# The token-wise tail of the second block in two halves of 256 tokens, the second half's stages placed among the expert pairs

## The chip, the cores and the metric

The kernel runs on one NeuronCore of a Trainium2 chip (trn2). The metric is the device time of one execution in microseconds (us), as the median of several runs; one more execution was recorded by the hardware profiler, and all rows below come from it.

## What is computed

Two transformer blocks on 512 tokens of width 1024, in fp32. The first block (attention and a feed-forward part) is not touched. The second block projects the normed tokens into twelve parts, runs two recurrences over the sequence and then a part that treats each token by itself; this part is called the tail here. Cut to what matters, in the reference's order:

```python
o_a = _gated_delta_rule(qa, ka, va, beta, log_alpha)
o_a = _rmsnorm(o_a, a_onorm[l]) * jax.nn.silu(a_gate)
y_a = o_a @ w_branch_a[l]
o_b = _hgrn2_recurrence(qb, 1.0 - f_gate, ib, jnp.log(f_gate))
o_b = _rmsnorm(o_b, b_onorm[l]) * jax.nn.sigmoid(b_gate)
y_b = o_b @ w_branch_b[l]
mix = jax.nn.sigmoid(g_a) * y_a + jax.nn.sigmoid(g_b) * y_b
x = x + mix @ w_out[l]
h2 = _rmsnorm(x, norm2[l])
x = x + _peer(h2, w_pq[l], sub_keys[l], expert_u[l], expert_v[l])
return _rmsnorm(x, final_norm)
```

`_peer` makes 2048 query columns from h2 (8 heads, two halves of 128), scores them against 128 keys each, takes the best 16 pairs of every head, and so has 128 experts for every token. For each of them it needs the dot product of the token with a row of `expert_u`, an exact Gelu, a gate, and the gated sum of rows of `expert_v`.

## The kernel before

**Weights.** All projections read one stream of weight chunks of 128 output columns (512 KB each), in the order of the list `STREAM`. SP loads them into a ring of four buffers; each load waits until PE is done with the chunk four places before (semaphore `chunk_done`). For fp32 accuracy a product is made of three matmuls: of each chunk ACT makes a rounded upper part `w_hi` (`upper`, L1266, two buffers), and POOL (`lower`, L2539) or DVE (L2079, `query_weight_low` L2497) the rest, the low part, by a subtraction into the ring's second name `ring_r`. `take` waits for the low part, `three` (L528 to L530) issues high by high, high by low and low by high. The operand on the other side is split in the same way. With 8 blocks of the inner dimension a chunk is 24 matmuls, 512 tokens wide.

**The order.** In the second block PE runs a_q, a_k, a_v, the delta rule, then a_gate, branch_a and g_a (8 chunks each, `project`), then b_f, b_q, b_i and the HGRN2 recurrence, then b_gate, branch_b, g_b, out2 and five of the 16 query chunks (pq). `gates_of` and `copies_of` on ACT and a loop on DVE take the results out of PSUM; `meet` and `through` are points at which engines wait for each other. Then come the experts.

**Experts.** There are 4 tiles of 128 tokens, 128 experts for each tile, worked off in 256 pairs. For one expert POOL gathers 128 rows of 8 KB, a u row and a v row for each token, with an indirect DMA (`gather`, L2576; 1 MB). It may start when PE has used the buffer it goes into (semaphore `v_used`); there are 8 buffers in the first 88 gathers and 10 after. DVE makes the dot products (L2515, waits for the gather), ACT the Gelu (L1870), the gated coefficient (L1876) and a diagonal matrix of it (L1880), and PE adds diagonal by v rows to the sum in PSUM (L1220 in the first token tile, L1242 in the later ones: two 512-wide matmuls for each expert, each an fp32 matmul in two passes on the array, so 8 passes a pair). Between pairs PE makes the other 11 query chunks (`query_half`, two halves each, under the first 37 pairs) and the key scores (`key_scores`, L1121), and DVE the top-16 lists of the coming pieces (`best`, L2415 to L2472, in 12 steps). Each engine's program is written out pair by pair; a step that waits holds up all that is behind it on its engine.

Of the kernel before, what the change touches and what calls it, by code (L numbers as in the profile page):

```python
# [61 lines left out]
UV = 10  # L62
ROWS = 8
# [29 lines left out]
CONV0, CONV1 = FIRST_OF["a_q"], FIRST_OF["a_gate"]  # L93
# [22 lines left out]
def build(nc, xT, weights, params, beta_alpha_w, consts, toeplitz, sinks, keys, final_norm, experts, out):  # L116

    with ExitStack() as ctx:
# [35 lines left out]
        hi2, low2 = second_names(("hi2_r", at_n, DT, SEQ), ("low2_r", at_arena + 7 * DT * SEQ, DT, SEQ))  # L154
        ff_lo, ff_hi = second_names(("ff_lo", at_arena + DT * L, FT, SEQ), ("ff_hi", at_arena + DT * L + FT * SEQ, FT, SEQ))
        QUERY_W = 4
        at_query_w = ROWS * 2 * D + 2 * PH * NKEYS + PH * SEQ
        query_w_r, = second_names(("query_w_r", at_arena + at_query_w, QUERY_W * DT, P))
        query_w_r = query_w_r[:, :, :].rearrange("p (c k) m -> p c k m", k=DT)
# [38 lines left out]
        query_w = region(at_query_w, QUERY_W * DT, P).rearrange("p (c k) m -> p c k m", k=DT)  # L198
# [68 lines left out]
        query_w_in = sem("query_w_in")  # L267
# [5 lines left out]
        query_low = sem("query_low")  # L273
# [47 lines left out]
            "dots", "gelu", "coef", "gates_set", "diag", "v_used", "y_ready", "y_act", "y_out", "stored")}  # L321
        uv_in = [sem(f"uv_in{i}") for i in range(UV)]
        uv_first = [sem(f"uv_first{i}") for i in range(8)]

        OFF_RING = FIRST_OF["pq"] + RING

        def home(n):

            if OFF_RING <= n < OFF_RING + QUERY_W:
                c = n - OFF_RING  # L330
                return query_w[:, c], query_w_r[:, c], query_w_in, 16 * (c + 1)
            p = n if n < OFF_RING else n - QUERY_W
            return ring[:, p % RING], ring_r[:, p % RING], chunk_in[p % RING], 16 * (p // RING + 1)
# [40 lines left out]

        uv = region(0, ROWS, 2 * D)
        at = ROWS * 2 * D
        sk = region(at, 2 * PH, NKEYS); at += 2 * PH * NKEYS
        qpk = region(at, 2 * PH, SEQ); at += 2 * PH * SEQ
        spare = region(at, 2 * D); at += 2 * D
        diag = region(at, UV, P); at += UV * P  # L380
# [4 lines left out]
        pair_sum = con[:, CONST["flip"][0]:CONST["level"][0]].rearrange("p (a b) -> p a b", b=TOPK * TOPK)  # L385
# [6 lines left out]
        gates = region(at, TT, PAIRS); at += TT * PAIRS  # L392
        assert at <= 8 * slot, at

        h2tok = [gtmp[:, :, :].rearrange("p a b -> p (a b)")[:, 0:D]]
        h2tok += [ring[:, i, :, :].rearrange("p a b -> p (a b)") for i in range(1, TT)]

        level_at = CONST["level"][0]
        first_rows = [uv[:, 0, :], uv[:, 1, :], uv[:, 2, :], uv[:, 3, :], con[:, level_at:level_at + 2 * D], spare]
        first_rows += [flat_h[:, 0:2 * D], flat_h[:, 2 * D:4 * D]]  # L400
        rows_of = [uv[:, i, :] for i in (4, 5, 6, 7, 0, 1, 2, 3)] + first_rows[4:6]
        UV0 = len(first_rows)
        assert CONST["iota16"][0] >= level_at + 2 * D

        EARLY = 5
        CHUNK_AT = [(0, 1), (3, 4), (5, 6), (8, 10), (12, 13), (15, 17), (18, 20), (22, 24), (27, 29), (31, 33), (35, 37)]
        HALF_AT = {CHUNK_AT[h // 2][h % 2]: h for h in range(2 * (16 - EARLY))}
        LOWER_AT = {CHUNK_AT[c][1] + 2: EARLY + c + PAIR for c in range(16 - EARLY - PAIR)}
        LOWER_AT[0] = EARLY + 1
        BY_DVE = FIRST_OF["pq"] + EARLY - 1  # L410
        SCORES_AT = {7: 2, 21: 3, 38: 4, 46: 5, 56: 6}
        TOKENS_AT = {39: 1, 40: 2, 41: 3}
        SWITCH = 88
        STEPS = 12
        TOP_AT = {}
        for _p, _first, _pairs in ((1, 0, 5), (2, 8, 5), (3, 22, 7), (4, 39, 7), (5, 47, 9), (6, 57, 7)):
            for _i in range(STEPS):
                _slot = _i * 2 * _pairs // STEPS
                TOP_AT.setdefault((_first + _slot // 2, _slot % 2), []).append((_p, _i))
        for n in range(PARTS, NPARTS - 2):  # L420
            for _after, _steps in ((2, (0, 1, 2)), (5, (3, 4, 5)), (8, (6, 7, 8)), (11, (9,)), (14, (10, 11))):
                TOP_AT[n * PART // 2 + _after, 1] = [(n + 3, _i) for _i in _steps]
        GATE_AT = {pair: _p for (pair, _), _steps in TOP_AT.items() for _p, _i in _steps if _i == 8}


        def piece(p):

            n = max(0, p - 1)
            heads = slice(p, p + 1) if p < 2 else slice(0, 2)
            bank = (6, 5)[p] if p < 2 else 6 + n % 2  # L430
            return n // PARTS, n % PARTS, heads, range(2 * heads.start, 2 * heads.stop), bank
# [3 lines left out]
        def buffer(e):  # L435

            n = e - SWITCH
            return (e % UV0, first_rows[e % UV0]) if e < SWITCH else (n % UV, rows_of[n % UV])

# [15 lines left out]
        outb, squares = (w_hi_f[:, i, :, :].rearrange("p a b -> p (a b)") for i in range(2))  # L455
# [8 lines left out]
        def _(sp):  # L464
# [3 lines left out]
            rounds = (OFF_RING - RING) // RING  # L468
# [6 lines left out]
            sp.wait_ge(chunk_done, FIRST_OF["out2"] + 1)  # L475
            for n in range(OFF_RING, OFF_RING + QUERY_W):
                sp.dma_start(home(n)[0], weights[n].rearrange("p (k m) -> p k m", m=P)).then_inc(query_w_in, 16)
            for n in range(RING + rounds * RING, CHUNKS):
                if OFF_RING <= n < OFF_RING + QUERY_W:
                    continue  # L480
                before = n - RING if n < OFF_RING or n >= OFF_RING + QUERY_W + RING else n - RING - QUERY_W
                sp.wait_ge(chunk_done, before + 1)
                sp.dma_start(home(n)[0], weights[n].rearrange("p (k m) -> p k m", m=P)).then_inc(home(n)[2], 16)
            sp.wait_ge(s["v_used"], SWITCH)
            sp.dma_start(h_all[:, :, META:L], h_rest.ap()).then_inc(h_moved, 16)
            for t in range(TT - 1):
# [10 lines left out]
        def _(pe):  # L497
# [7 lines left out]
            def take():  # L505
# [6 lines left out]
                elif n >= BY_DVE:  # L512
# [737 lines left out]
        def _(act):  # L1250
# [453 lines left out]
            def gates_of(name, func, full=None, hi=None, roots=None):  # L1704


                for n in range(8 + (full is not None)):
# [3 lines left out]
                    if n == 8:  # L1711
                        break
# [1018 lines left out]
```

## Time and profile before

| | us |
|---|---|
| median of 3 runs (lowest to highest) | 2975.89 (2974.45 to 2976.42) |
| span of the profiled execution | 2976.9 |
| PE busy, share of the span | 2631.3, 88% |
| DVE busy | 1695.2, 57% |
| ACT busy | 1116.7, 38% |
| POOL busy | 1021.0, 34% |
| a_gate to the end of g_a (1087.80 to 1221.57) | 133.77 |
| b_gate to the end of out2 (1454.11 to 1632.62) | 178.51 |
| pq to the first gather (1632.62 to 1656.42) | 23.80 |
| first gather to the end | 1320.5 |

The stretches were found from PE's timeline: each begins with the first matmul of its stage. A row of a stretch gives its start and end, its length, then for PE, PEld, DVE, ACT and POOL in this order the busy time with the count of instructions, then PE's granted clock as a share of full speed, the share of time for which the 16 DMA engines were busy, and GB/s. PE's matmuls are pipelined, so rows of neighbouring matmuls overlap and their pace is read from start to start. PEld is PE's loading of weights into the array. A row of a timeline gives start, duration, engine and line, and in brackets the idle time before it and who ended it.

### The profile page before, as it was taken

The page shows a single profiled execution, that of the slowest core. Times are in us where ns is not written, and L with a number is a line of the kernel's source. Part 1 is how long each engine was busy: PE and PEld are TensorE (multiplying, and loading weights), DVE is VectorE, ACT ScalarE, POOL GpSimd, SP SyncE. Part 2 cuts the span into 40 slices and gives each one's busy share as a digit, 9 for nine tenths or more (in the row PEclk, how much of TensorE's full clock was granted, in tenths as well). Part 3 has the DMA queues.
Part 4 walks back from the last instruction along what each step waited for, and adds up shares of the span by engine and source line. Part 5 has one row for each costly group of instructions (what it writes and reads, how often), then busy time and mean ns, then how long its engine had stood idle before and what let it go on. Part 6 is the DMA issues. An engine that isn't in the chain of part 4 may idle for free.

```text
span 2976.9 us, 31626 instructions
## 1 busy us (share of the span) xinstructions
PE 2631.3 (88%) x11146; PEld 1761.3 (59%) x11146; DVE 1695.2 (57%) x3199; ACT 1116.7 (38%) x2564; POOL 1021.0 (34%) x702
## 2 busy tenths in 40 slices
PE   7998999998998999999999999877777777777776
PEld 6776688885778978889788655333333333333322
DVE  2176444414686432459426677776666666666644
ACT  3255422223576353345634333333222322232222
POOL 3210344442000014443144444444443444444332
PEclk9998999999999999999999999999999999999999
DMA  4111233233320013321234899999999999999997
GB/s 149 52 36 43 72 98 99 92 106 122 134 85 8 2 57 94 97 78 43 92 96 134 347 408 419 419 421 422 422 421 421 421 422 418 419 420 417 411 422 324
DMA packets 118970, 682.02 MB, mean 229 GB/s; under 512 B 16360, under 2 KB 17832, under 8 KB 52400
## 3 DMA queue, kind: packets, MB, share of 16 engines
q0 software_dynamic: 73728, 536.90, 43.5%
q1 hardware_dynamic: 32720, 116.93, 12.5%
q10 hardware_dynamic: 12384, 26.38, 2.5%
q8 instruction: 82, 1.34, 0.2%
q14 instruction: 56, 0.46, 0.0%
HBM read 671.71 MB, written 8.45 MB: 228 GB/s over the span
## 4 chain that ended last, share of the span: by engine, by line
PE 56%; DMA 25%; DVE 10%; ACT 4%; issue 4%; POOL 1%; ACTq 0%; DVEq 0%; PEldq 0%; PEld 0%; POOLq 0%
DMA arena<-in_experts,arena 25%; PE ps L528 12%; PE ps L530 12%; PE ps L529 12%; PE ps L1242 5%; PE ps L1220 4%; DVE arena L2515 3%; PE ps L911 1%; PE ps L682 1%; PE ps L950 1%; ACT coef L1876 1%; PE ps L712 1%; PE ps L1068 1%; PE ps L928 1%; PE ps L822 1%
## 5 line engine op out<-in xcount | busy, mean ns | idle before, releaser
L1242 PE MATMUL ps<-arena 128*128 128x512 f32 x1384 | 659.3, 621 | 178.1 <-ACT arena L1880 177.9
L2539 POOL TENSOR_TENSOR ring_r<-ring,w_hi 128x1024 fp32r<-128x1024 f32 x171 | 416.6, 2437 | 1126.6 <-ACT w_hi L1266 1009.8
L2576 POOL DMA_INDIRECT arena<-in_experts,arena x437 | 477.1, 1092 | 596.4 <-PE ps L1242 451.7
L2515 DVE SCALAR_TENSOR_TENSOR arena<-arena,ring 128x1024 f32<-128x1024 f32 x346 | 420.8, 1225 | 314.8 <-DMA arena<-in_experts,arena 314.0
L1242 PEld LDWEIGHTS ps<-arena 128*128 128x128 f32 x1384 | 261.8, 197 | 563.5 <-ACT arena L1880 286.3
L528 PE MATMUL ps<-hi_r,w_hi 128*128 128x512 f32 x1120 | 452.5, 404 | 18.6 <-DVE low_r L2040 6.8
L530 PE MATMUL ps<-hi_r,ring_r 128*128 128x512 f32 x1088 | 425.9, 391 | 0.0
L1870 ACT ACTIVATE hgel<-hdot 128x2 f32<-128x2 f32 (+1 forms) x257 | 52.1, 203 | 793.4 <-DVE arena L2515 767.8
L529 PE MATMUL ps<-slot_r,w_hi 128*128 128x512 f32 x896 | 349.5, 390 | 0.0
L1266 ACT ACTIVATE w_hi<-ring 128x1024 fp32r<-128x1024 f32 x171 | 180.7, 1057 | 433.9 <-PE ps L530 427.6
L528 PEld LDWEIGHTS ps<-hi_r,w_hi 128*128 128x128 f32 x1120 | 211.8, 189 | 76.9 <-issue 26.6
L530 PEld LDWEIGHTS ps<-hi_r,ring_r 128*128 128x128 f32 x1088 | 205.6, 189 | 43.8
L1220 PE MATMUL ps<-arena 128*128 128x512 f32 x364 | 172.1, 615 | 29.0 <-ACT arena L1880 29.0
L529 PEld LDWEIGHTS ps<-slot_r,w_hi 128*128 128x128 f32 x896 | 168.7, 188 | 39.9 <-issue 6.5
L1880 ACT ACTIVATE arena<-con,coef 128x128 f32<-128x128 f32 x512 | 173.6, 386 | 0.1
L2515 DVE SCALAR_TENSOR_TENSOR arena<-arena,gtmp 128x1024 f32<-128x1024 f32 x91 | 111.2, 1224 | 61.5 <-DMA arena<-in_experts,arena 60.6
L1220 PEld LDWEIGHTS ps<-arena 128*128 128x128 f32 x364 | 69.7, 196 | 117.8 <-issue 75.8
L529 PE MATMUL ps<-low_r,w_hi 128*128 128x512 f32 x352 | 137.7, 391 | 0.0
L1876 ACT ACTIVATE coef<-arena,hgel 128x1 f32<-128x1 f32 x512 | 123.0, 287 | 8.6
L1242 PE MATMUL ps<-con,arena 128*128 128x512 f32 x152 | 78.2, 638 | 41.7 <-ACT arena L1880 41.6
L1488 ACT ACTIVATE w_hi<-ring 128x1024 fp32r<-128x1024 f32 x40 | 42.5, 1062 | 164.2 <-PE ps L530 164.2
L2576 POOL DMA_INDIRECT con<-in_experts,arena x53 | 55.6, 1050 | 113.5 <-PE ps L1242 79.1
(386 smaller groups left out, 4256.7 us busy)
## 6 DMA issues: line engine op xcount, KB each, us to landing
ring<-in_weights SPq DMA_DIRECT2D x211, 512.0 KB, 3.6
arena<-in_experts,arena POOLq DMA_INDIRECT x437, 17.7
h_rest<-h_all ACTq DMA_DIRECT2D x2, 2048.0 KB, 8.6
arena<-decay_rows ACTq DMA_DIRECT2D x2, 2048.0 KB, 14.0
arena<-low_rest ACTq DMA_DIRECT2D x2, 2048.0 KB, 10.4
h_all<-in_xT ACTq DMA_DIRECT2D x2, 1056.0 KB, 6.4
h_all<-in_xT ACTq DMA_DIRECT2D x1, 2048.0 KB, 7.6
low_rest<-slot_r ACTq DMA_DIRECT2D x1, 2048.0 KB, 7.5
```

Source lines behind the costliest of these rows:

```text
L528: mm(out, x[0], y[0], start=start, stop=False)
L529: mm(out, x[0], y[1], start=False, stop=False)
L530: return mm(out, x[1], y[0], start=False, stop=stop)
L1220: last = mm(ps[:, half, :], diag[:, at, :], rows_[:, D + half * 512:D + half * 512 + 512], start=e == 0, stop=False)
L1242: last = mm(ps[:, yb + half, :], diag[:, at, :], rows_[:, D + half * 512:D + half * 512 + 512], start=e % PAIRS == 0, stop=e == TT * PAIRS ...
L1266: fn(w_hi[:, n % PAIR], raw, ACT.Copy).then_inc(hi_ready, 1)
L1870: fn(hgel[:, g:g + n], hdot[:, g:g + n], ACT.Gelu).then_inc(s["gelu"], 1)
L1876: fn(coef[:, g + j:g + j + 1], gates[:, t, col:col + 1], ACT.Copy, scale=hgel[:, g + j:g + j + 1]).then_inc(s["coef"], 1)
L1880: fn(diag[:, g + j, :], ident, ACT.Copy, scale=coef[:, g + j:g + j + 1]).then_inc(s["diag"], 1)
L2515: last = v.scalar_tensor_tensor(rows_[:, 0:D], rows_[:, 0:D], 1.0, h2tok[t], ALU.mult, ALU.mult, accum_out=hdot[:, at:at + 1])
L2539: g_.tensor_tensor(low, raw, w_hi[:, n % PAIR].bitcast(F32), ALU.subtract).then_inc(w_ready, 1)
L2576: g_.indirect_dma_start(rows, None, experts, bass.IndirectOffsetOnAxis(ap=idxu[:, t, col:col + 1], axis=0)).then_inc(landed, 16)
```

## The change

The tail's stages get an order of their own in the stream: b_f, b_q and b_i now follow a_q, a_k and a_v, and behind them stand a_gate, g_a, branch_a, b_gate, g_b, branch_b, out2 and pq, 72 chunks. PE runs them twice, each time over 256 tokens (24 matmuls of 256 columns a chunk); SP loads these 72 chunks a second time.

- *First half* (`STRAIGHT`): 56 chunks up to out2 and two query chunks in one go, then key scores and the transposes of the tokens, six more query chunks, then the expert pairs. The other eight query chunks stand at pairs 0, 1, 3, 4, 6, 7, 9 and 10.
- *Second half* (`STEPS`, `STEP_PAIR`): the 56 chunks up to out2 and four query chunks are spread over pairs 12 to 110, in the pattern of two chunks to three pairs (12, 13, 15, 16, 18, ...), with gaps without a chunk at 84 to 88 and 101 to 104. The last 12 query chunks stand at every second pair from 114 to 136. At such a pair PE runs the chunk first, then the pair's two experts.
- *Low parts* of the tail's weights: in the first half DVE makes them (`tail_lows_to`), four query chunks apart; in the second half POOL, one chunk ahead, behind the two gathers of the pair.
- *Gates*: Sigmoid and Silu become 0.5 (1 + tanh(x/2)), made by ACT's Tanh (`tail_taken`), with the rest of it in DVE's operations (`tail_mix`). The upper and low part of the operands follow two and three steps later (`tail_upper`, `tail_lower`). Two PSUM banks alternate (`tail_bank`); `bank_given_back` is PE's wait for them.
- *Room*: the experts have 8 buffers throughout, the query weights have only the ring, the tokens' rows, gates and diagonals lie in other places; the first block's result is read back from memory by halves; five of the 18 meeting points are gone.

```diff
-UV = 10
-ROWS = 8
+UV = 8
...
-          ("a_q", 8), ("a_k", 8), ("a_v", 8), ("a_gate", 8), ("branch_a", 8), ("g_a", 8),
-          ("b_f", 8), ("b_q", 8), ("b_i", 8), ("b_gate", 8), ("branch_b", 8), ("g_b", 8),
-          ("out2", 8), ("pq", 16)]
+          ("a_q", 8), ("a_k", 8), ("a_v", 8), ("b_f", 8), ("b_q", 8), ("b_i", 8),
+          ("a_gate", 8), ("g_a", 8), ("branch_a", 8), ("b_gate", 8), ("g_b", 8), ("branch_b", 8), ("out2", 8), ("pq", 16)]
...
+SECOND = FIRST_OF["a_gate"]
+TAIL = CHUNKS - SECOND
+POSITIONS = CHUNKS + TAIL
+HW = SEQ // 2
...
+        def tail_bank(tile):
+
+            return ps[:, 4 + position(tile) % 2, 0:HW]
...
+        EARLY = 8
+        POOL_LOW0 = position((0, PQ, 2))
+        POOL_LOW1 = position((0, PQ, 6))
+        POOL_LOW2 = position((1, 0, 0))
...
+        STRAIGHT = [(0, stage, n) for stage in range(OUT2) for n in range(8)] + [None]
+        STRAIGHT += [(0, OUT2, n) for n in range(8)] + [None] + [(0, PQ, n) for n in range(2)]
+        STEPS = [(0, PQ, n) for n in range(EARLY, 2 * PH)]
+        STEP_PAIR = [0, 1, 3, 4, 6, 7, 9, 10]
+        SECOND_STEPS = [(1, stage, n) for stage in range(OUT2) for n in range(8)] + [None] * 3
+        SECOND_STEPS += [(1, OUT2, n) for n in range(8)] + [None] * 3 + [(1, PQ, n) for n in range(4)]
+        B0, B1 = 12, 112
+        STEP_PAIR += [B0 + k * (B1 - B0) // len(SECOND_STEPS) for k in range(len(SECOND_STEPS))]
+        STEPS += SECOND_STEPS
+        LAST_H = STEP_PAIR[STEPS.index((1, OUT2, 7)) + 3]
+        STEPS += [(1, PQ, n) for n in range(4, 2 * PH)] + [None] * 3
+        STEP_PAIR += [114 + 2 * n for n in range(2 * PH - 4 + 3)]
+        AT_PAIR = {}
+        for _j, _pair in enumerate(STEP_PAIR):
+            AT_PAIR.setdefault(_pair, []).append(_j)
...
+                elif POOL_LOW0 <= n < POOL_LOW1:
+                    pe.wait_ge(w_ready, VLOW0 - (CONV1 - CONV0) + n - POOL_LOW0 + 1)
+                elif n >= POOL_LOW2:
+                    pe.wait_ge(w_ready, VLOW0 - (CONV1 - CONV0) + POOL_LOW1 - POOL_LOW0 + n - POOL_LOW2 + 1)
+                elif n >= VLOW1:
+                    pe.wait_ge(tail_low, n + 1 - VLOW1 - (POOL_LOW1 - POOL_LOW0) * (n >= POOL_LOW1))
                 else:
-                    pe.wait_ge(w_ready, n + 1 - (CONV1 - CONV0) * (n >= CONV1) - (VLOW1 - VLOW0) * (n >= VLOW1))
...
-            project(8, (hi2, parts(7)), SEQ, True, last_chunk(4))
-            through(11)
-            project(8, (parts(3), parts(4)), SEQ, True)
-            project(8, (hi2, parts(7)), SEQ)
-            through(12)
-
-            project(16, (hi2, parts(7)), SEQ)
-            meet(pe, 13)
-            QB, KB, KQ = tokens(6), tokens(3), tokens(8)
+            project(16, (hi2, parts(7)), SEQ, True, last_chunk(4))
...
+            def tail_tile(tile):
+
+                if tile is None:
+                    return
+                h, stage, n = tile
+                assert count["chunk"] == position(tile)
+                w = take()
+                g = position(tile) - SECOND
+                if g >= 2:
+                    bank_given_back(tile_at(g - 2))
+                if h and stage == 0 and n == 0:
+                    pe.wait_ge(low_back, 1)
+                src = tail_parts(tile)
+                for k in range(DT):
+                    if n == 0:
+                        if stage == 0 and h == 0:
+                            count["norm"] += 1
+                            pe.wait_ge(norm_ready, count["norm"])
+                        if stage in (2, 5, OUT2, PQ):
+                            made_in = {2: 0, 5: 3, OUT2: 5, PQ: OUT2}[stage]
+                            pe.wait_ge(operand_ready, operand_count((h, made_in, k)))
+                    last = three(tail_bank(tile), [p[:, k, :] for p in w], [x[:, k, :] for x in src], k == 0, k == DT - 1)
+                last.then_inc(chunk_done, 1)
...
+            for tile in STRAIGHT:
+                tail_tile(tile)
...
+            for pair in range(TT * PAIRS // 2):
+                t, of_tile = pair // (PAIRS // 2), pair % (PAIRS // 2)
+                yb = 2 * (t % 2)
+                for j in AT_PAIR.get(pair, ()):
+                    tail_tile(step(j))
...
+            def tail_taken(tile):
+
+                if tile is None:
+                    return
+                h, stage, n = tile
+                act.wait_ge(chunk_done, position(tile) + 1)
+                if position(tile) + PAIR < POSITIONS:
+                    upper(position(tile) + PAIR)
+                if tile == (0, 0, 0):
...
+                if stage in (0, 3):
+                    at = gate_count(tile)
+                    if at > 2:
+                        act.wait_ge(gate_used, at - 2)
+                    fn(gtmp[:, at % 2, 0:HW], found, ACT.Tanh, scale=0.5).then_inc(gate_made, 1)
...
+                for j in AT_PAIR.get(pair, ()):
+                    tail_taken(step(j))
+                    tail_upper(step(j - 2))
...
+            def tail_lows_to(to):
+
+                while lowered["next"] <= min(to, POSITIONS - 1):
+                    n = lowered["next"]
+                    lowered["next"] += 1
+                    if not POOL_LOW0 <= n < POOL_LOW1 and n < POOL_LOW2:
+                        dve.wait_ge(hi_ready, n + 1)
+                        v.tensor_tensor(home(n)[1], home(n)[0], w_hi[:, n % PAIR].bitcast(F32), ALU.subtract
+                                        ).then_inc(tail_low, 1)
...
+                for j in AT_PAIR.get(pair, ()):
+                    if step(j) is not None:
+                        tail_lows_to(position(step(j)) + 1)
+                    tail_mix(step(j - 1))
+                    tail_lower(step(j - 3))
...
-            def gather(e, rows, landed):
+            for n in range(POOL_LOW0, POOL_LOW1):
+                lower(n, n + 1)
+
+            def gather(e):
...
+                if e >= UV:
+                    pool.wait_ge(s["v_used"], e - UV + 1)
...
+            lowered = POOL_LOW2
+            for e in range(UV):
+                gather(e)
+            for pair in range(TT * PAIRS // 2):
+                for e in (2 * pair + UV, 2 * pair + UV + 1):
+                    if e < TT * PAIRS:
+                        gather(e)
+                for j in AT_PAIR.get(pair, ()):
+                    if step(j) is not None:
+                        while lowered <= min(position(step(j)) + 1, POSITIONS - 1):
+                            lower(lowered, lowered + 1)
+                            lowered += 1
```

## Rows read from the trace of the kernel before

**Rows 1.** The page's part 2: busy share of the DMA engines, 40 slices, in tenths.

```profile
DMA  4111233233320013321234899999999999999997
```

**Rows 2.** The page's part 4: the chain of waits, share of the span by engine.

```profile
PE 56%; DMA 25%; DVE 10%; ACT 4%; issue 4%; POOL 1%; ACTq 0%; DVEq 0%; PEldq 0%; PEld 0%; POOLq 0%
```

**Rows 3.** Stretches: start:end length, busy us (instructions) per engine, PEclk, DMA share, GB/s.

```profile
1087.80:1221.57 133.77, 133.09 (x580) 108.64 (x581) 41.87 (x25) 51.11 (x68) 55.12 (x23) 1.00 0.30 91
1454.11:1632.62 178.51, 177.22 (x773) 144.51 (x773) 79.63 (x61) 72.64 (x99) 74.56 (x31) 1.00 0.33 103
1632.62:1656.42 23.80, 23.80 (x119) 20.17 (x120) 19.00 (x54) 8.61 (x14) 7.24 (x4) 1.00 0.63 221
2020.00:2900.00 880.00, 678.45 (x1511) 278.00 (x1511) 572.76 (x1361) 261.91 (x919) 369.45 (x348) 0.96 1.01 420
```

**Rows 4.** Stretch 2020 to 2900, gathers alone; another stretch; the gather's group (mean ns).

```profile
2020.00:2900.00 880.00, 369.45 (x348) 0.96 1.01 420
...
1740.00:1900.00 160.00, 151.21 (x452) 81.63 (x452) 110.13 (x264) 55.80 (x180) 76.02 (x64) 1.00 1.01 416
...
L2576 POOL DMA_INDIRECT arena<-in_experts,arena x437 | 477.1, 1092 | 596.4 <-PE ps L1242 451.7
```

**Rows 5.** Timeline, POOL: start, us, instruction, [idle before <-releaser]; the first gather.

```profile
1656.42 2.04 POOL L2576 DMA_INDIRECT arena<-in_experts,arena  x1 [8.56 <-DVE arena L2471]
```

**Rows 6.** Timeline: ACT's w_hi copies beside 512-wide tiles; PE in 256-wide tiles.

```profile
1511.60 1.06 ACT L1266 ACTIVATE w_hi<-ring 128x1024 fp32r<-128x1024 f32 x1 [3.90 <-PE ps L530]
1517.04 1.06 ACT L1266 ACTIVATE w_hi<-ring 128x1024 fp32r<-128x1024 f32 x1 [3.90 <-PE ps L530]
...
1330.10 0.28 PE L528 MATMUL ps<-w_hi,hi_r 128*128 128x256 f32 x1
...
1335.02 0.28 PE L530 MATMUL ps<-w_hi,slot_r 128*128 128x256 f32 x1
```

**Rows 7.** Low parts: DVE's group (mean ns); timeline of DVE and POOL around 1102.

```profile
L2079 DVE TENSOR_TENSOR ring_r<-ring,w_hi 128x1024 fp32r<-128x1024 f32 x24 | 29.2, 1222 | 33.3 <-ACT w_hi L1266 31.1 <-PEq L339 2.2
...
1100.08 0.69 DVE L2252 TENSOR_TENSOR h_all<-h_all,gtmp 128x512 f32<-128x512 f32 x1 [0.54 <-ACT gtmp L1721]
1102.90 2.50 DVE L2252 TENSOR_TENSOR h_all<-h_all,gtmp 128x512 f32<-128x512 f32 x1 [2.13 <-ACT gtmp L1721]
...
1102.46 2.39 POOL L2539 TENSOR_TENSOR ring_r<-ring,w_hi 128x1024 fp32r<-128x1024 f32 x1 [4.01 <-ACT w_hi L1266]
```

**Rows 8.** Timeline: a pair on PE, the gather behind it, two gathers in a row.

```profile
1765.36 3.59 PE L1220 MATMUL ps<-arena 128*128 128x512 f32 x8
...
1769.23 1.83 POOL L2576 DMA_INDIRECT arena<-in_experts,arena  x1 [0.78 <-PE ps L1220]
...
1660.00 1.45 POOL L2576 DMA_INDIRECT arena<-in_experts,arena  x1 [0.30 <-issue]
```

**Rows 9.** Timeline, PE and its weight loads, after idle times of different length.

```profile
1955.83 7.13 PE L1220 MATMUL ps<-arena 128*128 128x512 f32 x16 [3.19 <-ACT arena L1880]
...
2126.87 1.98 PE L1242 MATMUL ps<-con,arena 128*128 128x512 f32 x4 [1.26 <-ACT arena L1880]
...
2134.74 12.26 PE L1242 MATMUL ps<-arena 128*128 128x512 f32 x24 [4.17 <-ACT arena L1880]
...
2677.84 5.40 PE L1242 MATMUL ps<-arena 128*128 128x512 f32 x8 [2.55 <-ACT arena L1880]
...
2137.01 0.33 PEld L1242 LDWEIGHTS ps<-arena 128*128 128x128 f32 x1 [0.52 <-ACT arena L1880]
2137.86 0.33 PEld L1242 LDWEIGHTS ps<-arena 128*128 128x128 f32 x1 [0.52 <-issue]
```

**Rows 10.** Timeline, ACT: a pair's Gelu and the table load behind it; group of loads.

```profile
2125.80 0.20 ACT L1870 ACTIVATE hgel<-hdot 128x2 f32<-128x2 f32 x1 [3.67 <-DVE arena L2515]
2127.12 1.28 ACT L1822 ACT_TABLE_LOAD   x1
...
L1870 ACT ACT_TABLE_LOAD x20 | 25.7, 1283 | 47.5 <-DVE arena L2515 42.8 <-DVE h_all L2515 4.8
```

More of the change, by code:

```diff
@@ L401, in build @@
[L401 to L409, printed above, removed]
@@ L419, in build @@
                 TOP_AT.setdefault((_first + _slot // 2, _slot % 2), []).append((_p, _i))
[L420 to L423, printed above, removed]
+        SCORES_AT = {6: 3, 12: 4, 113: 9, 124: 10}
+        SCORES_AT.update({16 * (_p - 2) - 8: _p for _p in range(5, NPARTS + 1) if _p not in (9, 10)})
@@ L1122, in key_scores @@
                               sk[:, 4 * part + j, :], start=True, stop=True)
                 last.then_inc(s["sc_mm"], 1)
-            def query_half(n, half):
-                if half == 0:
-                    query["w"] = take()
-                    query["at"] = at = count["evac"]
-                    count["evac"] += 1
-                    pe.wait_ge(evac, at - 2)
-                for k in range(half * DT // 2, half * DT // 2 + DT // 2):
-                    last = three(ps[:, 2 + query["at"] % 3, :], [p[:, k, :] for p in query["w"]],
-                                 [x[:, k, :] for x in (hi2, parts(3))], k == 0, k == DT - 1)
-                if half:
-                    last.then_inc(chunk_done, 1)
@@ L1193, in _ @@
-            first_two_queries()
-            sums_by_token(tokens(0))
+                    for j in range(4):
+                        last = mm(ps[:, 2 * (t % 2) + half, j * P:(j + 1) * P],
+                                  h_half[:, 4 * half + j, t % 2 * P:(t % 2 + 1) * P], ident, start=False, stop=False)
+                last.then_inc(h_used, 1)
+            for tile in STRAIGHT:
+                tail_tile(tile)
+                if tile == (0, 0, 0):
+                    sum_chunk(4 + NC, NC - 1)
@@ L1728, in copies_of @@
                     fn(target[:, n, :], ps[:, bank_of(name, n), :], func).then_inc(evac, 1)
-            gates_of("a_gate", ACT.Silu, OA, parts(3), 4)
-            meet(act, 11)
-            YA = tokens(0)
-            copies_of("branch_a", YA)
-            gates_of("g_a", ACT.Sigmoid)
-            meet(act, 12)
             FG, BC = tokens(2), tokens(4)
@@ L1799, in _ @@
-            gates_of("g_b", ACT.Sigmoid, tokens(1), parts(2))
-            meet(act, 17)
-            for n in range(8):
-                if n == 7:
-                    fetch_log_and_exp()
-                tile()
-                act.wait_ge(evac, TILE["out2"] + n + 1)
-                fn(hi2[:, n, :], h_all[:, n, META:L], ACT.Copy, scale=param("norm2")[:, n:n + 1]).then_inc(xhi_ready, 1)
-                square(tokens(0)[:, n, :], h_all[:, n, META:L])
-            act.dma_start(sk, keys.rearrange("p (n k) -> p n k", k=NKEYS)).then_inc(keys_in, 16)
```

657 lines of the change are left out of this document (342 added, 315 removed).

## The prediction

> **What bounds the kernel now.** I read the 40 slices first [rows 1]. The DMA engines are busy 9 tenths in slices 24 to 39, and at most 4 tenths up to slice 22: the expert part is bound by the gathers, the part ahead of it by something else. The chain of waits says by what [rows 2]: PE 56% and the DMA that gathers experts 25%. The table of stretches puts prices on both [rows 3]. From a_gate to g_a PE is busy for 133.09 of 133.77 us, from b_gate to out2 for 177.22 of 178.51, with the DMA at 0.30 and 0.33; under the experts (2020 to 2900) it is the reverse, PE 678.45 of 880.00 with the DMA at 1.01. So the change offers PE work to a stretch where PE has some 200 us of idle time and the DMA none, and takes it from stretches where PE has none.
>
> **What one pair of experts costs.** 2020 to 2900 holds 348 gathers, two to a pair: 880/174 = 5.05 us a pair [rows 4]. A gather is 1 MB; at 420 GB/s two are 4.99 us, so that is the DMA. One 512 KB weight chunk beside them is 0.524/0.420 = 1.25 us. PE needs 8 passes of 512 for a pair; 16 take 7.13 (1955.83 [rows 9]), 0.43 each and the last one's tail, so a pair 3.44 us. The part before, from the first gather [rows 5] to the span's end, is 1320.5 us: 256 x 5.05 = 1293, 11 chunks x 1.25 = 14, some 13 for start and end.
>
> **The change, part A: what goes from the straight part.** a_gate, branch_a and g_a stood alone between 1087.80, a_gate's first matmul, and 1221.57, b_f's [rows 3]: 133.8 us go, less some 1.8 (an estimate) for the last sum of the delta rule, which stays: -132. b_gate to out2 (32 chunks of 512 columns, 178.5 us) is replaced by 56 chunks of 256 columns (seven stages instead of four, half the tokens). A 512 chunk takes 5.44 us, which is the period of ACT's w_hi copies [rows 6]; a 256 column matmul is issued every 0.12 us (1330.10 to 1335.02: 41 intervals) [rows 6], so 24 make 2.88 us. That is PE's share alone. Weights must be made in the same time: w_hi 1.06 on ACT, low part 1.22 on DVE [rows 7], each with about 0.15 to 0.25 of handing over, 2.8 us after PE let go of the buffer two tiles ahead: just hidden by one tile of 2.88. The mix operation that gives the PSUM bank back stands behind the low part on DVE (0.4 more, an estimate from 1.22 for 1024 columns), so in the stages evacuated by DVE (40 of 56 tiles) two tiles take some 6.1 instead of 5.76. I take 3.05 a tile, 171 us, and 9 for the two stage boundaries at which PE must wait for its operand (before out2 and before pq): 180 us, +1.5; ends 2.88 and 3.4 a tile, -8 and +21. From pq to the first gather (1656.42) 23.8 us [rows 3, 5] becomes some 22, since the two query tiles are half as wide and the top-k behind them is the same: -2. The evacuations become Tanh in 256 columns; no row shows a Tanh, but ACT's copy of 1024 columns is 1.06 [rows 6], a quarter as wide costs less, and PE's 2.88 hides both. **A = -132** (ends -145 and -112).
>
> **Part B: what comes under the experts.** 71 chunks more than before pass while gathers run (82 instead of 11): 71 x 1.25 = 89 us if the DMA stays the bound. It does not, by the order of the waits, in pairs 12 to 100. There, tiles of the second half stand at two of every three pairs. PE runs tile j, then the two experts of that pair. POOL has, in its program for that pair, the gathers that refill those experts' buffers, each of which waits for its expert to be used, and only behind them the low part of tile j+1. PE meets tile j+1 at the head of the next pair and waits for that low part; queued behind it on PE are the next pair's experts, and on POOL the next gathers wait for those. So where two tiles stand in neighbouring pairs, there is a ring with nothing beside it: end of the pair's second expert, 0.44 to the start of its gather (the pair that began at 1765.36, 8 passes of 0.43, ends at 1768.8, its gather starts at 1769.23 [rows 8]), 1.09 the gather's mean on POOL [rows 4], 0.30 between instructions (1660.00 [rows 8]), the low part 2.39 [rows 7], some 0.15 to PE: **4.4 us** in which PE does nothing. Its ends: 4.2 if gather and low part both take their shortest; with the lock of [rows 7] between DVE and POOL, up to 1 us more, below. No row of before shows a low part between gathers; a reason excludes a gain from it, since it only adds to POOL's line.
>
> Three pairs with two tiles are then: tile 2.88, pair 3.44, wait 4.4, tile 2.88, two pairs 6.88, and a wait of 1.0 at the next tile (its low part ends 4.4 after the pair before last, and one pair of 3.44 covers most): **21.4 us**, against 3 x 5.05 = 15.15 before and 15.15 + 2.5 = 17.6 if the DMA stayed the bound.
>
> **The clock on top.** After an idle time of 4.17 (2134.74) the weight loads come every 0.85 us (2137.01 to 2137.86), twice the 0.43: the 1.2 GHz level, and 24 passes take 12.26 instead of 10.3, 1.9 lost; after 1.26 (2126.87) four take 1.98, no loss [rows 9]. There are 12 idle times of 4.1 to 4.5 between 1900 and 2900, this row among them, and all are followed by such a loss; five passes at 0.85 make 5 x 0.42 = 2.1, which I take. A wait of 4.4 in every cycle is on the wrong side: 21.4 + 2.1 = **23.5 us a cycle**. The DMA, at 7 MB in 23.5 us, is then far from its limit.
>
> The sum: pairs 0 to 11 with 8 late query tiles 12 x 5.05 + 8 x 1.25 = 71; pairs 12 to 83, 24 cycles, 564; the gap 84 to 88 25, less 8 because gathered rows are waiting; out2 (89 to 100), 4 cycles, 94; gap 20; the first four query tiles (105 to 113) 55; pairs 114 to 137, a query tile every second pair, low part long ready, DMA the bound again, 24 x 5.05 + 12 x 1.25 = 136; the 118 pairs left 596; start and end 13. Together 1566, **B = +245**. The second half's work on DVE (0.4 to 0.85 of mixing, 0.42 of low part, a 12-step top-k thinned to 14 pairs) and ACT (1.06, some 0.6, and the pair's own 1.3, 2125.80 to 2127.12 [rows 10]) fits into 10 us a pair with a tile; the cover is the wait itself, and without it DVE would still be at some 5 of 5.9 us. Eight buffers instead of ten cost nothing: 1740 to 1900, with eight, ran the DMA at 1.01 too [rows 4].
>
> Span: 2976.9 - 132 + 245 = 3089.9. The median of the runs stands 1.0 under the profiled span: **3089 us**.
>
> **The rivals.** *The overlap works* (other side). If low parts are there when PE arrives, the second half costs its bytes: -132 + 89 = -43, 2933 us. For it: the DMA's 1.01 and PE's 200 idle us [rows 3]. Against it: the order on POOL. The point: with all else as above, the kernel breaks even at 19.4 us a cycle (1320.5 + 132 = 1452.5; less the 908 outside the 28 cycles; by 28), that is 3.4 of waits and slow clock per cycle where I count 7.5; it would need the gathers' waits to be met a pair earlier than the program has them. *The clock holds*: the same ring, without the 2.1: 28 x 2.1 = 59 less, 3030 us. For it: idle times of 2.5 to 3.2 are followed by no loss (1955.83) as often as by one (2677.84: 8 passes in 5.40) [rows 9], and 4.4 is not far above. *Lock and late POOL*: a two-input operation of DVE and a low part on POOL exclude each other (the DVE row at 1102.90 took 2.50 instead of 0.69 while POOL's ran [rows 7]); with DVE some half busy under the experts, each of POOL's three steps may find it taken, up to 1 us a wait: 28 x 2 = 56 more, 3145 us. *Tables*: gates now use Tanh between Gelus. If the two stood in different tables, each of the 32 gate tiles under the experts would bring two loads of 1.28 [rows 10]; ACT has 4.4 us to spare at tiles that PE waits for and about 1 at the others, so 16 x 1.6 = 26 to 32 x 2.57 = 82 more, 3115 to 3171. The trace shows loads between Exp and Gelu (20 at L1870 [rows 10]), none that could tell of Tanh.
>
> The Trainium skill (ScalarE: Activation LUTs, "Table sets: the hidden batching unit") lists tanh with exp and with sigmoid and names gelu's set without it; by that page alone the loads of the last rival would come. It also gives 2.66 us for a whole switch, an estimate of 85 us for 32 of them; the rows' 1.28 is the part this trace shows, and no run here shows the pair Tanh and Gelu.
>
> **How the numbers follow.** Forecast 0.50 (ring and slow clock, 3070 to 3110), clock holds wholly or in part 0.24, lock 0.10, tables 0.05, overlap works 0.11. The range must hold 8 in 10: from 3005 (clock holds, A at its better end, some waits shorter) to 3155 (lock, A at its worse end); it leaves out the overlap and the far end of the tables. 0.2%, about 6 us, is what a measurement of this kernel can tell from no change. Faster 0.11 is the overlap; same 0.03 is the break-even of 19.4 a cycle, between it and the clock's case; slower 0.86 the rest.
>
> **What would show it.** In after: b_f starts right behind the delta rule, 132 us earlier; the first gather at about 1524. Between there and +560 us the DMA's slices fall to some 6 to 7 tenths, POOL's low parts stand right behind gathers, and PE's idle time ahead of the 256-wide tiles is put down to POOL, about 4.4 at every second tile and 1 at the other, followed by PEclk under 9. From pair 138 the pace is 5.05 again. I am wrong if PE's waits there come from DVE or ACT, if they are under 2 us, or if the pace of three pairs is near 17.6.

## The result and the profile after

The changed kernel takes 3086.4 us (median of 4 runs, 3084.69 to 3089.35) against 2976.15 of the kernel before in the same series: 1.0372 times the time, 95% interval 1.0357 to 1.0386. The forecast was 3089 us. The profiled execution's span is 3087.6 us.

From part 2 of the page (40 slices, tenths), PE, its granted clock and the DMA:

```profile
PE   8998999998989999999987778887888987777777
...
PEclk9999999998999999999999988898999999999999
DMA  4111222333310021245698888888989999999998
```

The straight tail lies in slices 18 to 20. From slice 22 to 28 the DMA stands at 8, where the kernel before reached 9 as soon as the experts ran [rows 1], and PEclk falls to 8 in slices 24 to 26 and 28. That is the stretch with second-half tiles; neither the DMA nor PE at full clock fills it. The chain of waits:

```profile
PE 61%; DMA 14%; POOL 8%; DVE 7%; ACT 5%; issue 4%; ACTq 0%; PEldq 0%; DVEq 0%; POOLq 0%; PEld 0%
```

Against [rows 2] the DMA has gone from 25% to 14%, and POOL, which stood at 1%, holds 8%: gathers and low parts now stand in the chain. The stretches (start:end length, busy time of PE, PEld, DVE, ACT and POOL with counts, PEclk, DMA share, GB/s) are the first half's straight tail, pq to the first gather, pairs 12 to 83, and a late stretch with gathers alone:

```profile
1322.50:1502.57 180.07, 172.00 (x1367) 166.85 (x1367) 103.95 (x151) 91.25 (x140) 0.00 (x0) 0.99 0.53 173
1502.57:1522.29 19.72, 17.98 (x146) 17.52 (x147) 15.44 (x52) 8.86 (x17) 9.81 (x4) 1.00 0.40 130
...
1613.90:2162.40 548.50, 442.57 (x1746) 288.00 (x1746) 318.09 (x668) 165.50 (x481) 276.75 (x191) 0.89 0.85 321
2500.00:2900.00 400.00, 306.91 (x691) 124.82 (x692) 268.18 (x658) 119.37 (x419) 167.52 (x159) 0.97 1.01 421
```

The first gather starts at 1522.29, 134.1 us earlier than at 1656.42 [rows 5]. Behind it the kernel needs 1565.3 us instead of 1320.5. PE's granted clock in pairs 12 to 83 is 0.89, the DMA's share 0.85; from 2500 to 2900 both are as under the experts before [rows 3].

The terms of the sum beside what the trace shows (a pair starts with the first of its 8 expert matmuls; one of the 24 cycles, with tiles at pairs 60 and 62, has no neighbouring tiles):

| term | forecast, us | measured, us |
|---|---|---|
| first half's straight tail, 56 tiles | 180 | 180.1 |
| pq to the first gather | 22 | 19.7 |
| A, to the first gather | -132 | -134.1 |
| pairs 0 to 11 | 71 | 76.3 |
| pairs 12 to 83, 24 cycles | 564 | 548.5 |
| one cycle of three pairs | 23.5 | 22.9 |
| gap, pairs 84 to 88 | 17 | 25.5 |
| out2, pairs 89 to 100 | 94 | 89.8 |
| pairs 101 to 113 | 75 | 75.8 |
| pairs 114 to 137 | 136 | 138.6 |
| the 118 pairs left, start and end | 609 | 610.7 |
| B, behind the first gather | +245 | +244.8 |

### The profile page after: what moved, and what is told of

It reads as the page before. It is cut to its first block, busy times and chain, and to the rows that moved or that the text cites. A ratio compares the mean times of both kernels' runs of the same rounds, so it can differ in the third digit from the quotient of the medians.

```text
span 3087.6 us, 35654 instructions
## 1 busy us (share of the span) xinstructions
PE 2696.8 (87%) x12874; PEld 1899.4 (62%) x12874; DVE 1802.3 (58%) x3363; ACT 1181.0 (38%) x2711; POOL 1076.5 (35%) x720
## 4 chain that ended last, share of the span: by engine, by line
PE 61%; DMA 14%; POOL 8%; DVE 7%; ACT 5%; issue 4%; ACTq 0%; PEldq 0%; DVEq 0%; POOLq 0%; PEld 0%
PE ps L1308 13%; PE ps L617 13%; PE ps L618 12%; PE ps L619 12%; DMA arena<-in_experts,arena 7%; DMA h_all<-in_experts,arena 7%; POOL ring_r L2662 5%; POOL arena L2705 3%; PE ps L1000 1%; PE ps L771 1%; PE ps L1039 1%; DVE arena L2633 1%; DVE h_all L2633 1%; PE ps L801 1%; DVE arena L2391 1%
## 5 line engine op out<-in xcount | busy, mean ns | idle before, releaser
L1308 PE MATMUL ps<-arena,n_all 128*128 128x512 f32 x1792 | 834.9, 610 | 165.7 <-ACT n_all L1964 165.7
L1308 PEld LDWEIGHTS ps<-arena,n_all 128*128 128x128 f32 x1792 | 330.9, 194 | 601.7 <-issue 331.3
L617 PE MATMUL ps<-hi_r,w_hi 128*128 128x512 f32 (+1 forms) x1376 | 498.5, 362 | 111.1 <-POOL ring_r L2662 87.6
L619 PE MATMUL ps<-hi_r,ring_r 128*128 128x512 f32 (+1 forms) x1376 | 485.4, 353 | 0.0
L2633 DVE SCALAR_TENSOR_TENSOR arena<-arena,con 128x1024 f32<-128x1024 f32 x224 | 333.2, 1499 | 128.6 <-DMA arena<-in_experts,arena 126.1
L2633 DVE SCALAR_TENSOR_TENSOR arena<-arena 128x1024 f32<-128x1024 f32 x224 | 281.5, 1260 | 197.8 <-DMA arena<-in_experts,arena 196.8
L618 PE MATMUL ps<-half_r,w_hi 128*128 128x256 f32 x1152 | 349.7, 304 | 0.0
L618 PEld LDWEIGHTS ps<-half_r,w_hi 128*128 128x128 f32 x1152 | 246.2, 214 | 3.6 <-issue 3.6
L617 PE MATMUL ps<-half_r,w_hi 128*128 128x256 f32 x512 | 162.0, 316 | 48.4 <-POOL ring_r L2662 46.6
L1964 ACT ACTIVATE n_all<-con,coef 128x128 f32<-128x128 f32 x512 | 173.7, 386 | 0.1
L617 PEld LDWEIGHTS ps<-half_r,w_hi 128*128 128x128 f32 x512 | 106.2, 208 | 75.4 <-POOL ring_r L2662 68.9
L618 PE MATMUL ps<-slot_r,w_hi 128*128 128x512 f32 x320 | 126.2, 394 | 0.0
```

What stands on the lines that cost most here:

```text
L617: mm(out, x[0], y[0], start=start, stop=False)
L618: mm(out, x[0], y[1], start=False, stop=False)
L619: return mm(out, x[1], y[0], start=False, stop=stop)
L1308: last = mm(ps[:, yb + half, :], diag(at), rows_[:, D + half * 512:D + half * 512 + 512], start=e % PAIRS == 0, stop=e % PAIRS == PAIRS - 1)
L1964: fn(diag(g + j), ident, ACT.Copy, scale=coef[:, g + j:g + j + 1]).then_inc(s["diag"], 1)
L2633: last = v.scalar_tensor_tensor(rows_[:, 0:D], rows_[:, 0:D], 1.0, h2tok[t], ALU.mult, ALU.mult, accum_out=hdot[:, at:at + 1])
```

## The experiments

**The ring in one cycle.** Rows of the changed kernel's timeline, PE, POOL, then PE again: a pair, the gather that waits for its second expert, the low part behind it, the first three matmuls of the tile, and the next pair. The two rows behind them are ACT's diagonals for that next pair, and PE's waits for low parts between 1605 and 2290 (us in total, times, longest).

```profile
1707.63 3.60 PE L1308 MATMUL ps<-arena,n_all 128*128 128x512 f32 x8
...
1711.50 1.04 POOL L2705 DMA_INDIRECT arena<-in_experts,arena  x1 [0.69 <-PE ps L1308]
1712.57 2.51 POOL L2662 TENSOR_TENSOR ring_r<-ring,w_hi 128x1024 fp32r<-128x1024 f32 x1
...
1715.13 0.58 PE L617 MATMUL ps<-hi_r,w_hi 128*128 128x256 f32 x1 [3.90 <-POOL ring_r L2662]
1715.51 0.41 PE L618 MATMUL ps<-half_r,w_hi 128*128 128x256 f32 x1
1715.72 0.41 PE L619 MATMUL ps<-hi_r,ring_r 128*128 128x256 f32 x1
...
1720.42 5.74 PE L1308 MATMUL ps<-arena,n_all 128*128 128x512 f32 x12
...
1710.05 0.68 ACT L1964 ACTIVATE n_all<-con,coef 128x128 f32<-128x128 f32 x2
...
PE ps L617 <- POOL ring_r L2662: 123.8, 52, 5.4
```

The pair's eight passes end at about 1711.1. The gather starts at 1711.50, the low part at 1712.57, the tile at 1715.13, after 3.90 us in which PE did nothing, although the diagonals of its next pair had been there since 1710.73. The gather waited for PE, the low part stands right behind it in POOL's order, and the tile waited for the low part. The tile then runs at 0.21 us a matmul (1715.51 to 1715.72) where 0.12 is its pace at full clock [rows 6]: 24 of them take 5.1 instead of 2.9 us. So one wait of 3.90 costs 6.1. Between 1605 and 2290 PE waits 52 times for a low part, 124 us in all: 3.6 to 5.4 at the 27 neighbouring tiles in it, 1.7 at most at the others. The experiments ask how much of the loss is the order of the steps, how much is POOL's load, and how much is the clock.

### The low part ahead of the gathers

In POOL's program the loop over the lows moves ahead of the two gathers:

```diff
             for pair in range(TT * PAIRS // 2):
+                for j in AT_PAIR.get(pair, ()):
+                    if step(j) is not None:
+                        while lowered <= min(position(step(j)) + 1, POSITIONS - 1):
+                            lower(lowered, lowered + 1)
+                            lowered += 1
                 for e in (2 * pair + UV, 2 * pair + UV + 1):
                     if e < TT * PAIRS:
                         gather(e)
-                for j in AT_PAIR.get(pair, ()):
...
```

> One edit to the changed kernel: in POOL's program for a pair with a second-half tile, the low part of the next tile stands ahead of the pair's two gathers instead of behind them. Theory (the ring experts, gather, low part, tile): the low part no longer waits for the pair's experts, the waits of 3.6 to 5.4 us at neighbouring tiles vanish, and with them the slow clock; a cycle of three pairs goes from 22.6 us to the DMA's 17.6: 28 x 5.0 = 140 less, about 2945 us (2930 to 2975). Rival 1 (POOL is simply too loaded under the experts: two gathers and a low part, wherever it stands): the low part delays the gathers by 2.4 us a tile, the rows come later, nothing is gained: 3060 to 3090. Rival 2 (another wait follows, ACT's diagonals or DVE's dot products): cycles of 18.5 to 20.5, 2970 to 3030.

Measured: 2937.44 us, 0.9865 of the kernel before (0.9848 to 0.9881). The stretch of pairs 12 to 83, a gather and the low part behind it on POOL, PE's waits between 1605 and 2340, and DVE's dot products of one operand form (count, busy, mean ns), first in this run, then in the changed kernel:

```profile
1611.20:2034.80 423.60, 396.51 (x1747) 249.43 (x1745) 349.20 (x665) 171.02 (x480) 296.33 (x192) 0.99 1.01 414
...
1699.78 0.94 POOL L2705 DMA_INDIRECT arena<-in_experts,arena  x1 [0.76 <-PE ps L1308]
1700.73 2.39 POOL L2662 TENSOR_TENSOR ring_r<-ring,w_hi 128x1024 fp32r<-128x1024 f32 x1
...
PE ps L1308 <- ACT n_all L1964: 56.3, 36, 4.0
PE ps L1258 <- ACT rstd_tok L1914: 0.3, 1, 0.3
...
L2633 DVE SCALAR_TENSOR_TENSOR arena<-arena,con 128x1024 f32<-128x1024 f32 x224 | 361.2, 1623 | 110.9 <-DMA arena<-in_experts,arena 106.1 <-ACT con L1926 2.5 <-DVE gtmp L2604 0.2
L2633 DVE SCALAR_TENSOR_TENSOR arena<-arena,con 128x1024 f32<-128x1024 f32 x224 | 333.2, 1499 | 128.6 <-DMA arena<-in_experts,arena 126.1 <-DVE gtmp L2604 0.2
```

423.6 us for 24 cycles are 17.65 each, the DMA's 17.6; its share is 1.01 and the clock 0.99. In that stretch and the next (1605 to 2340) PE waits not once for a low part; its waits are for the diagonals of experts, which follow the gathers, and one of 0.3 us for something else. POOL does the same instructions as in the changed kernel (296 us busy here, 277 there), so load was not the cause: the order was. A cycle of 17.65 also leaves nothing to the second rival, which needed 18.5 or more. The low part at 1700.73 belongs to the next pair in POOL's program: it stands ahead of that pair's gathers and runs while PE works. The dot products show what it costs DVE to meet POOL's low parts: 1623 ns on average and 1499 in the changed kernel, against 1225 in the next run. It costs the kernel nothing that can be told apart here, because the DMA bounds the stretch.

### The low parts by DVE

```diff
-        POOL_LOW2 = position((1, 0, 0))
+        POOL_LOW2 = POSITIONS
```

> One edit to the changed kernel: the second half's low parts are made by DVE (behind the pair's dot products, one tile ahead) instead of POOL, which then has gathers alone. Theory (ring): the ring is gone as well, since DVE's dot products run ahead of PE; 17.6 to 18.5 a cycle, about 2950 us (2930 to 2985), also without low parts on POOL that lock DVE out. Rival (DVE becomes the bound: 2.5 of dots, 1.2 of low part, 0.8 of mixing and 0.4 of operand, and the top-k steps, in a pair): 20 to 22 a cycle, 3010 to 3070. Against the run with the low part ahead of the gathers it tells what POOL's lows cost DVE by the lock.

Measured: 2932.76 us, 0.9853 (0.9836 to 0.9869). The same views of the stretch and of the dot products:

```profile
1610.00:2031.90 421.90, 394.64 (x1746) 247.83 (x1744) 316.18 (x711) 171.44 (x480) 181.28 (x144) 1.00 1.02 419
...
L2633 DVE SCALAR_TENSOR_TENSOR arena<-arena,con 128x1024 f32<-128x1024 f32 x224 | 273.3, 1225 | 151.9 <-DMA arena<-in_experts,arena 148.6
```

17.58 us a cycle, DMA share 1.02, clock 1.00. DVE's busy time in the stretch is 316 us, less than the 349 of the run before although it makes the lows as well: its dots take 1225 ns again, and POOL's 296 us fall to 181. The rival that DVE becomes the bound falls. The intervals of this run and the one before overlap; they are not told apart. Both beat both kernels. This one, 43 us under the kernel before, lies within 1 us of what the prediction gave for a second half that costs nothing but its bytes (2933). The bytes bear that out: behind the first gather 544.8 MB pass in the kernel before and 582.4 here, and the difference of 37.6 MB is 89.5 us at 420 GB/s, where 89 was worked out. That the sum fits to 1 us is partly luck: the first gather comes 138.5 us earlier than before and not 132, and behind it the kernel takes 92.9 us more and not 89 (140.6 and 99.0 in the run before).

### The wait filled with work

Ahead of the wait at the 28 tiles that follow a tile of the pair before, PE runs 24 matmuls of 256 columns into the tile's own bank; the tile overwrites them. The order on POOL is that of the changed kernel.

```diff
+                if position(tile) in FILLED:
+                    at = position(tile)
+                    pe.wait_ge(hi_ready, at + 1)
+                    for i in range(24):
+                        mm(tail_bank(tile), w_hi[:, at % PAIR, i % DT, :],
+                           w_hi[:, at % PAIR, 2:4, :].rearrange("p a b -> p (a b)"), start=True, stop=True)
                 w = take()
```

> One edit to the changed kernel: ahead of the wait for the low part, at the 28 tiles that follow a tile of the pair before, PE runs 24 matmuls of 256 columns more (2.9 us of work at full clock), into the tile's own PSUM bank; their result is overwritten by the tile. Theory (slow clock after the idle time): the wait is filled, the clock holds, about 2 us of every cycle come back for more work done: 28 x 1.9 = 53 less, about 3033 us (3025 to 3050). Rival (the clock costs nothing, the cycle is set by the ring of waits alone, whose steps on PE run late for other reasons): no change, 3086. Second rival (PE's own work is what is short): 28 x 2.9 = 81 more, 3167.

Measured: 3043.63 us, 1.0229 (1.0210 to 1.0248): 43 us less than the changed kernel for 28 x 2.9 = 81 us more work on PE. The stretch, and one of the waits that are left:

```profile
1610.20:2120.30 510.10, 465.58 (x2299) 315.80 (x2298) 331.44 (x670) 165.85 (x481) 284.10 (x190) 1.00 0.91 346
...
1717.21 0.35 PE L621 MATMUL ps<-hi_r,w_hi 128*128 128x256 f32 x1 [0.95 <-POOL ring_r L2672]
```

The clock is 1.00 instead of 0.89, a cycle 510.1/24 = 21.25 instead of 22.85. So the slow clock is worth 1.6 us a cycle, where 2.1 was forecast, and the rest of the loss, 21.25 less 17.6, is the ring itself. Both rivals fall, since they had no change or 81 us more.

### The low part between the two gathers

```diff
                 for e in (2 * pair + UV, 2 * pair + UV + 1):
                     if e < TT * PAIRS:
                         gather(e)
-                for j in AT_PAIR.get(pair, ()):
-                    if step(j) is not None:
...
+                    for j in AT_PAIR.get(pair, ()):
+                        if step(j) is not None:
...
```

> One edit to the changed kernel: POOL makes the next tile's low part between the two gathers of the pair, so it waits for the pair's first expert only, not for the second. Theory (the ring's length sets the wait): the first gather can start 1.7 us before the pair ends on PE, so the wait at neighbouring tiles falls from about 4.0 to some 2.2 us, the one at the other tiles vanishes, and at 2.2 us of idle time the clock holds: a cycle of 16.1 + 2.2 = 18.3 us against 22.6, 28 x 4.3 = 120 less, about 2966 us (2950 to 2985). Were the clock lost at 2.2 us as well: 20.3 a cycle, 3022. Rival (the loss was a whole step of the order, low part behind or ahead of any gather): no gain while a gather stands ahead, 3060 to 3090.

Measured: 2994.44 us, 1.0053 (1.0033 to 1.0074), outside both numbers. The stretch; the gather and the low part on POOL; the tile that waited; weight loads of that tile, early and later; and another tile behind such a wait, with weight loads at the same place in it:

```profile
1613.30:2083.20 469.90, 418.52 (x1747) 272.27 (x1746) 359.19 (x670) 166.36 (x481) 296.96 (x190) 0.94 0.96 374
...
1655.77 1.18 POOL L2705 DMA_INDIRECT arena<-in_experts,arena  x1 [2.25 <-PE ps L1308]
1656.96 2.35 POOL L2662 TENSOR_TENSOR ring_r<-ring,w_hi 128x1024 fp32r<-128x1024 f32 x1
...
1659.37 0.39 PE L617 MATMUL ps<-hi_r,w_hi 128*128 128x256 f32 x1 [2.16 <-POOL ring_r L2662]
...
1660.07 0.19 PEld L617 LDWEIGHTS ps<-hi_r,w_hi 128*128 128x128 f32 x1
1660.19 0.19 PEld L618 LDWEIGHTS ps<-half_r,w_hi 128*128 128x128 f32 x1
...
1661.03 0.33 PEld L617 LDWEIGHTS ps<-hi_r,w_hi 128*128 128x128 f32 x1
1661.24 0.33 PEld L618 LDWEIGHTS ps<-half_r,w_hi 128*128 128x128 f32 x1
...
1719.95 0.39 PE L617 MATMUL ps<-hi_r,w_hi 128*128 128x256 f32 x1 [1.92 <-POOL ring_r L2662]
...
1721.72 0.19 PEld L617 LDWEIGHTS ps<-hi_r,w_hi 128*128 128x128 f32 x1
1721.84 0.19 PEld L618 LDWEIGHTS ps<-half_r,w_hi 128*128 128x128 f32 x1
```

The wait is 2.16 us at this tile and 1.9 to 3.0 at the 28 neighbouring tiles between 1605 and 2290, as the ring's length gives it (2.2 was expected), and the waits at the other tiles are gone. But the cycle is 469.9/24 = 19.6, between the 18.3 of a clock that holds and the 20.3 of one that is lost every time. The granted clock is 0.94. In the tile at 1659.37 the weight loads come every 0.12 us at first (1660.07 to 1660.19) and every 0.21 later (1661.03 to 1661.24), so the clock falls to 1.2 GHz between 0.8 and 1.7 us into the tile, after a wait of only 2.16. In the tile at 1719.95, after a wait of 1.92, they still come every 0.12 as far in. The 24 matmuls of a tile tell the two kinds apart: from the first start to the last they take 3.9 to 4.4 us in 19 of the 28 tiles, behind waits of 1.92 to 3.02, and 2.85 in the other nine, behind waits of 1.92 to 2.46. What decides between them at equal waits is not shown.

### The same order, with the wait filled

Both edits together, with 14 matmuls instead of 24.

> Two edits to the changed kernel: the low part between the two gathers, as in the run before (2994 us, waits of 2.1 us, a cycle of 19.6 us, granted clock 0.94 in pairs 12 to 83), and ahead of those 28 waits 14 matmuls of 256 columns more (1.7 us), overwritten by the tile. Theory (that run still lost the clock, at waits of only 2.1 us): with the waits filled the clock holds and the cycle falls to some 18.2 us or to the DMA's 17.6: 28 x 1.4 to 2.0 = 39 to 56 less, 2938 to 2955 us, although PE does 47 us more work. Rival (another wait makes the 19.6, ACT's diagonals, for which PE waits 15 times there): no change or 10 to 47 us more, 2990 to 3040.

Measured: 2965.89 us, 0.9964 (0.9949 to 0.9978).

```profile
1609.80:2057.10 447.30, 431.46 (x2068) 288.52 (x2067) 355.10 (x670) 167.63 (x481) 302.50 (x191) 1.00 0.99 394
...
1711.32 0.39 PE L621 MATMUL ps<-hi_r,w_hi 128*128 128x256 f32 x1 [0.30 <-POOL ring_r L2672]
```

The clock is 1.00 and a cycle 447.3/24 = 18.6 us. The kernel is 28.5 us faster although PE does 28 x 1.7 = 47 us more work, so the slow clock made at least 1.0 of the 19.6. It is less of a gain than expected (2938 to 2955 us): PE is busy for 431 of 447 us, and its own work in a cycle, 16.1 and 1.7 of filling, leaves 0.8 for waits such as the 0.30 shown. The rival, ACT's diagonals as the hidden bound, falls: in pairs 12 to 83 PE waits for them once, 2.3 us, in this run as in the one before.

The runs in one table:

| run | time, us | cycle, us | PEclk, pairs 12 to 83 | DMA share |
|---|---|---|---|---|
| kernel before, the same pairs without tiles | 2976 | 15.3 | 0.98 | 1.01 |
| changed kernel | 3086.4 | 22.9 | 0.89 | 0.85 |
| wait filled | 3043.6 | 21.3 | 1.00 | 0.91 |
| low part between the gathers | 2994.4 | 19.6 | 0.94 | 0.96 |
| between, and wait filled | 2965.9 | 18.6 | 1.00 | 0.99 |
| low part ahead of the gathers | 2937.4 | 17.7 | 0.99 | 1.01 |
| low parts by DVE | 2932.8 | 17.6 | 1.00 | 1.02 |

## Why the prediction was right, step by step

**Part A** was right in its sum (-134.1 for -132) and partly for the wrong reason inside. (Its ends add up to -142 and -113, where -145 and -112 stand; nothing hangs on that.) The tiles run at 3.01 us where DVE gives the bank back and at 2.88 where ACT does, as the working had it, a little under the 3.05 taken. The 9 us set aside for the two operand boundaries are not spent there (1.24 and 1.05 us of waits) but at the start of the tail, which the prediction had not looked at:

```profile
1330.02 1.06 ACT L1332 ACTIVATE w_hi<-ring 128x1024 fp32r<-128x1024 f32 x1 [3.37 <-issue]
1330.98 1.10 ACT L1748 ACTIVATE arena<-ps,small 128x1024 f32<-128x1024 f32 x1
1332.11 1.06 ACT L1749 ACTIVATE arena<-arena 128x1024 f32<-128x1024 f32 x1
1333.18 1.28 ACT L1873 ACT_TABLE_LOAD   x1
...
1335.46 0.47 PE L617 MATMUL ps<-hi_r,w_hi 128*128 128x256 f32 x1 [3.85 <-DVE gtmp L2460]
```

ACT stands in the last sums of the recurrence (L1748, L1749) and then loads a table for the first Tanh; PE waits 3.85 us for the bank that the new tile needs. The two errors cancel, which is luck. Nor does -134.1 hold to the microsecond: in the other five profiles here, of programs that are the same up to this point, the first gather comes at 1515.9 to 1521.5 instead of 1522.3.

**The mechanism of part B** stood as written: the ring experts, gather, low part, tile, at two of three pairs, and it was undone by the order alone. Its wait was 4.0 us on average at 27 neighbouring tiles (3.63 to 5.39) where 4.4 was summed: the low part follows a gather within 0.03 us (1711.50 + 1.04 to 1712.57), the 0.30 of [rows 8] stands between two gathers only, and PE starts 0.05 behind the low part and not 0.15 (1712.57 + 2.51 to 1715.13). Where both gathers ran beside DVE's operations and took up to 1.9, single waits reach 5.4. Of the signs that were named, one was missed: the DMA's slices stand at 8 tenths and not at 6 or 7, since its share is 0.85 at 321 GB/s. Eight buffers cost nothing, as forecast: from pair 138 to the end a pair takes 595.4/118 = 5.05 us.

That B came out within 1 us is luck as well. The cycles and out2 were 19.7 us cheaper than forecast; the gap, pairs 0 to 11 and the remaining terms were 18.9 dearer.

**The clock** was the right sign and somewhat too dear: 1.6 us a cycle by the filled run, for 2.1. In the changed kernel all 27 neighbouring tiles between 1605 and 2290 ran slow, by 1.8 us on average. The step from which the clock was read, idle times of 4.2 in [rows 9], was safe on its side; what the prediction said of the other side, that 2.5 to 3.2 us cost nothing as often as something, could not be carried to a shorter wait as free of cost: in the run with the low part between the gathers 19 of 28 waits of 1.9 to 3.0 us were followed by the slow clock.

**The rivals.** The overlap that works is the time that two experiments reach, 2937 and 2933 for the 2933 worked out, once the condition holds that the prediction gave for it, low parts that are there when PE arrives. It did not need the gathers' waits to be met a pair earlier, as the prediction had it: it was enough to take the low part out from behind them. The break-even was put at 19.4 us a cycle; the runs at 18.6 (2966) and 19.6 (2994) put it at 19.0, between them in proportion. The tables fall: the groups of the changed kernel (count, busy, mean ns) are

```profile
L1956 ACT ACT_TABLE_LOAD x21 | 26.9, 1283 | 28.8 <-DVE arena L2633 25.9 <-DVE h_all L2633 2.8
L1873 ACT ACTIVATE gtmp<-ps 128x256 f32<-128x256 f32 x32 | 11.7, 367 | 0.0
L1876 ACT ACTIVATE arena<-ps 128x256 f32<-128x256 f32 x32 | 11.7, 366 | 0.0
```

32 and 32 Tanhs, half of them between Gelus, and one table load more than before at the Gelu's line (21 for 20 in [rows 10]), and none at a Tanh's line behind the first gather. The last load ahead of each of the second half's 32 Tanhs is one at the Gelu's line. The Trainium skill's list (ScalarE: Activation LUTs, "Table sets: the hidden batching unit") has tanh in the sets of exp and sigmoid and does not name it in gelu's. This trace disagrees, and the measurement decides: Tanh and Gelu stood side by side without a load. The lock between DVE and POOL is there, as dots of 1499 ns in the changed kernel against 1225 where DVE makes the lows. In the ring it cost at most what the waits have above their shortest, 4.0 less 3.63, an estimate of 28 x 0.4 = 11 us where the rival had 56.

**The gap** at pairs 84 to 88 was credited with 8 us for rows already gathered. It took 25.5 us, with the DMA's share at 1.00, which is the pace of 5 pairs bound by the DMA, so that credit was not there.

## What to carry to other kernels

In an engine's written order, an instruction that waits for a late event holds up all behind it: put the work that others need next ahead of such a wait, above all if the event comes from the engine that needs that work. Here one swap of two loops on POOL was worth 149 us, and turned a loss of 3.7% into a gain of 1.35%. Before work is moved under a stretch with idle time, follow one turn of the ring through every engine's order and add up what stands in it alone; the idle share of an engine says only what could be gained.

## What the runs showed of the hardware beyond what was expected

- PE's clock fell to 1.2 GHz in 19 of 28 tiles behind waits of only 1.92 to 3.02 us, which came about every 20 us (granted clock 0.94), and held in nine behind 1.92 to 2.46, so the length of the wait alone did not decide; in the kernel before, 3.19 in one place had cost nothing [rows 9]. Behind waits of 3.6 to 5.4 us it fell in all 27. Matmuls without use in the waits brought 1.00 and made the kernels 29 and 43 us faster.
- A low part on POOL starts 0.03 us behind a gather, the next gather 0.30 us behind a gather.
- DVE's dot products of one form, two operands in SBUF, took 1623 ns on average in the run in which POOL makes the second half's low parts ahead of the gathers, and 1225 in the run in which DVE makes them.
